# Parameters and first weight tile issued from ScalarE's DMA queue in a hybrid encoder layer

## The edit

The loads of prm and of the first weight tile leave SyncE's program and are issued by ScalarE ahead of everything else that it does. SyncE's first issue is the first row of x, its second the second weight tile. The waits on the semaphores stay as they were.

```diff
@@ SyncE
-            load(prm[:, :], A["prm"], prm_in)
             rows(0)
-            load(wraw[0][:, :], A["wz"][0], wz_in[0])
             load(wraw[1][:, :], A["wz"][1], wz_in[1])
             rows(1)
             load(feat[:, :], A["feat"], filt_in)
@@ ScalarE
+            act.dma_start(prm[:, :], A["prm"]).then_inc(prm_in, 16)
+            act.dma_start(wraw[0][:, :], A["wz"][0]).then_inc(wz_in[0], 16)
             act.wait_ge(const_ready, 1)
             fn(qr[:, :], half[:, 0:2], ACT.Identity)
             act.wait_ge(prm_in, 16)
```

## The program it belongs to

```python
xn = _rmsnorm(x, attn_norm_w)
proj = xn @ w_in
hy, q_lat, kv_lat, k_rope = ...          # columns of proj
y_hy = _hyena(hy, ...)                   # short conv, gating, long convolution
y_mla = _mla(q_lat, kv_lat, k_rope, ...) # latent attention, 8 heads
x = x + concat(_rmsnorm(y_hy), _rmsnorm(y_mla)) @ w_out
x = x + square(relu(_rmsnorm(x) @ w_mlp1)) @ w_mlp2
x = x + sigmoid(x @ w_ple_gate) * _rmsnorm(p_l @ w_ple_proj)
```

## Baseline

| what | value |
|---|---|
| time, median of 3 runs | 507.89 us (507.37 to 508.42) |
| the profiled execution: its own time | 502.72 us |
| its span, slowest core (the others from 498.2 us) | 500.9 us |
| busy: PE / VectorE / ScalarE / GpSimd | 478.2 / 335.3 / 268.0 / 111.4 us |
| moved by DMA | 67.48 MB, mean 135 GB/s |
| granted TensorE clock, mean of each core | 0.990 to 0.996 |

### Its profile

One profiled execution on the slowest core, in us unless ns is written; L12 is line 12 of the kernel. 1 busy time (PEld: TensorE's weight loads), 2 busy tenths in 40 slices (PEclk: granted clock), 3 DMA queues, 4 the chain that ended last, 5 costly groups with the idle time before them and its releaser, 6 DMA issues. The chain is left out here.

```text
span 500.9 us, 7394 instructions; the slowest of 8 cores (498.2 to 500.9 us)
## 1 busy us (share of the span) xinstructions
PE 478.2 (95%) x2918; PEld 406.1 (81%) x2918; DVE 335.3 (67%) x406; ACT 268.0 (53%) x462; POOL 111.4 (22%) x79
## 2 busy tenths in 40 slices
PE   0999999999999999999989999999999999999996
PEld 0687787888899955545445999999999999999996
DVE  2470688825353438899984556666999987676765
ACT  3596542412214579888875021353666666555553
POOL 0000220000000144879793410031322222000000
PEclk9999999999999999999998899999999999999999
DMA  8999711202051200000002910307986998888801
GB/s 201 317 299 263 215 44 41 94 1 84 1 136 75 90 1 0 1 1 2 1 0 58 302 75 2 127 1 237 299 275 209 288 288 260 265 248 266 236 33 52
DMA packets 19226, 67.48 MB, mean 135 GB/s; under 512 B 2583, under 2 KB 3543, under 8 KB 18936
## 3 DMA queue, kind: packets, MB, share of 16 engines
q1 hardware_dynamic: 19192, 67.01, 43.6%
HBM read 66.35 MB, written 0.66 MB: 134 GB/s over the span
## 5 line engine op out<-in xcount | busy, mean ns | idle before, releaser
L1477 DVE TENSOR_TENSOR wsl<-ring,wsh 128x1024 fp32r<-128x1024 f32 x69 | 90.7, 1337 | 22.6 <-ACT wsh L1239 22.4
L1239 ACT ACTIVATE wsh<-ring 128x1024 fp32r<-128x1024 f32 x69 | 72.8, 1057 | 36.5 <-PE ps L911 36.5
L910 PE MATMUL ps<-xwp,wsh 128*128 128x320 f32 x256 | 66.4, 347 | 0.0
L910 PE MATMUL ps<-hidp,wsh 128*128 128x320 f32 x256 | 66.1, 346 | 0.0
L559 PE MATMUL ps<-XH,wh 128*128 128x512 f32 (+1 forms) x192 | 51.0, 375 | 12.2 <-ACT wh L1068 11.4
L911 PE MATMUL ps<-xwp,wsl 128*128 128x160 f32 x256 | 60.4, 236 | 0.0
L911 PE MATMUL ps<-hidp,wsl 128*128 128x160 f32 x256 | 60.4, 236 | 0.0
L1402 POOL TENSOR_TENSOR Y<-Y,prod 128x512 f32<-128x512 f32 (+1 forms) x30 | 48.7, 1638 | 19.9 <-DVE prod L1477 18.4
L559 PEld LDWEIGHTS ps<-XH,wh 128*128 128x128 f32 x192 | 32.6, 192 | 21.1 <-issue 14.2
L911 PEld LDWEIGHTS ps<-xwp,wsl 128*128 128x128 f32 x256 | 48.9, 191 | 0.0
L559 PE MATMUL ps<-XL,wh 128*128 128x512 f32 (+1 forms) x192 | 48.9, 363 | 0.0
(11 more groups left out here) (241 smaller groups left out, 969.1 us busy)
## 6 DMA issues: line engine op xcount, KB each, us to landing
ring<-ring SPq DMA_DIRECT2D x81, 512.0 KB, 5.9
xraw<-xT SPq DMA_DIRECT2D x8, 640.0 KB, 12.0
xtok<-xtok SPq DMA_DIRECT2D x10, 512.0 KB, 8.5
ring<-wz SPq DMA_DIRECT2D x8, 512.0 KB, 9.0
early<-ring SPq DMA_DIRECT2D x3, 512.0 KB, 6.3
wql<-wql SPq DMA_DIRECT2D x1, 1024.0 KB, 5.9
plew<-plew SPq DMA_DIRECT2D x1, 1024.0 KB, 14.2
fmask<-mask SPq DMA_DIRECT2D x2, 384.0 KB, 12.2
```

Of the source, the lines that this page charges most:

```text
L910: mm(out, cols(wsh[i % SPLIT], k, P), moving, start=k0 + k == 0, stop=k0 + k == last)
L1239: fn(wsh[i % SPLIT][:, :], raw_tile(r)[:, :], ACT.Copy).then_inc(ws_hi, 1)
L1477: return V_.tensor_tensor(out, a, b, op)
```

## Timing with the edit

Change in run time: +0.29%.

| | before | changed |
|---|---|---|
| time, median of 20 runs each | 507.46 us | 508.71 us |
| ratio, changed to before (95% interval) | | 1.0029 (1.0016 to 1.0041) |
| span of the profiled execution, slowest core | 500.9 us | 506.4 us |
| the same, when the changed kernel was profiled again | | 502.6 us |
| mean granted TensorE clock of each core | 0.990 to 0.996 | 0.981 to 0.987; again 0.990 to 1.000 |

The account below looks back on a forecast made before the run. The prediction took TensorE to bound the kernel. At its start, +1.38 us for x sharing the engines less 0.44 us for earlier issue gave about +0.9 us, of which +0.7 us was taken: 508.6 us, range 507.0 to 509.7.

Parts of the forecast that it names:

- Whatever moves the first matmul moves the end: Whole kernel: TensorE bounds it, 478.2 of 500.9 us, so a shift of its start moves the end by about as much.
- A second queue makes a load that the start needs late: Loads before 11.4 us: engines already at a 0.79 share, so what one transfer gains by a second queue another loses.
- That x would be the late one, and the cast of the weight tile would follow it at once: Kernel start: x, sharing evenly, ends after nearly all of the tile, about +0.9 us; the weight cast then follows at once.
- the landing of x alone to set the start: Before the first matmul at 11.40 us: the weight tile was there by 10.20 us, so only x's landing sets the start.
- The term for the shared engines: Start of the kernel: x sharing evenly with the first weight tile, +1.38 - 0.44, about +0.9 us.
- The forecast of +0.7 us: Whole kernel: most of the about +0.9 us at the start taken as the loss, giving 508.6 us.
- That the parameters have slack: Start of the kernel: ScalarE first uses the parameters at 8.89 us, so they have slack; no size given.
- The way to the other side: Loads at the start: engines take queues by order of issue, x keeps its lead, only 0.44 us remain, about 507.4 us.
- x issued 0.44 us earlier: Start of the kernel: x takes the parameters' place, issued at 0.74 instead of 1.18 us, 0.44 us earlier.

## Looking back

### Why the prediction was right, and where it was not

The kernel became 0.29% slower (1.0029, interval 1.0016 to 1.0041; a repeat gave 1.0029 again). The main cause: the first weight tile, moved to a second DMA queue behind the parameters, lands later, so the first matmul of a kernel that TensorE bounds runs 1.5 us later (median of the cores 10.92 us before, 12.45 us after, 12.70 us in the repeat).

**Whatever moves the first matmul moves the end: right.** From the first matmul to the end the slowest core took 489.5 us before and 489.6 us in the changed kernel's second profile, and the same within 0.2 us when the parameters or the tile alone were moved. In that second profile each stage began 1.6 to 1.7 us later than before, from the first matmul to the last stage. The 0.29% of the time is about 1.5 us, which is the shift of the start. It holds as long as the loads behind the start keep their times: with the second tile held back too, TensorE began 1.2 us earlier than before and the kernel took 1.0076 of the time.

**A second queue makes a load that the start needs late: right in kind.** The engines gained nothing from it: on the slowest core they moved 2.07 MB from 2 to 11 us, before 2.13 MB. With x ahead of the parameters but all loads in one queue the kernel took 0.9998 (0.9989 to 1.0008) of the time before, so the loss needs the second queue. With the weight tile alone in it, the cast of the first row of x went from 7.85 to 8.96 us in the median and the kernel took 1.0014 (1.0005 to 1.0023) of the time before. There x was the late one, as the prediction had it, but not by even turns with the tile: the parameters, still ahead of x, took turns with the tile, of whose 144 packets 134 were moved from 2 to 5 us against 167 of SyncE's queue, 144 of them the parameters'. No run let the tile and x take turns with no parameters ahead of either, so what that alone would cost is not shown.

**That x would be the late one, and the cast of the weight tile would follow it at once: wrong.** This is the step that failed. The prediction let x share the engines with the tile and left the parameters out, since they have slack. It also took the landing of x alone to set the start, which was so on the slowest core; on four of the eight cores ScalarE had waited for the tile as well, for 0.27 to 1.18 us. But the main part is that the engines moved about one packet of each queue in turn: from 2 to 7 us 175 packets of SyncE's queue and 156 of ScalarE's. The parameters are 128 packets of 456 bytes, which, ahead of the tile, stood opposite the 5,120-byte packets of x. So x was hardly slowed, the cast of x began no later than before (7.52 us in the median, before 7.85), and a tenth of the tile's bytes had been moved at 7 us. The rest of it took turns with the second tile. ScalarE stood idle for 2.5 us between the two casts on the slowest core, and the tile was cast at 11.25 us in the median, before at 9.72. The Trainium skill, DMA: Bandwidth & Descriptors, section Queues, rings and completion order, says that each engine goes round the queues that have work, one packet at a time; the trace agrees that they take turns, with 175 against 156 packets. The Trainium skill puts about 9 to 17 descriptors into a packet there. Here the turns were finer, of about one row (the profile counts each row as a packet): at 9 rows or more to a turn the parameters, 8 rows for each of the 16 engines, would have passed in one.

Two runs show both halves of this. With the parameters no longer ahead of the tile in ScalarE's queue, it was moved whole by 7 us. With the changed order kept but the second tile held back until the first had landed, the first was cast at 8.54 us in the median and TensorE began at 9.72 us, though that kernel took 1.0076 of the time before, since the second tile was then late in its turn.

**The size: too small.** The term for the shared engines, +0.9 us on the start, was worked out for x; the start moved by 1.5 us. No run shows x and the tile in even turns, from which the term was worked out. The forecast of +0.7 us, a discount on it, was half of what was measured. The range of 507.0 to 509.7 us held 508.71 us. That the forecast, 508.6 us, lay so near is luck: it started from 507.89 us, and in the comparison the kernel before took 507.46 us. A loss beyond 0.2%, which came, had been given 0.37, a little less than a change within 0.2% (0.43).

**That the parameters have slack: wrong, and without cost.** Moved alone to ScalarE's queue, they were first used at 7.42 us instead of 2.92, and the cast of x then waited for them, but no later than it had waited for x; the kernel took 0.9986 (0.9970 to 1.0001) of the time before. What they cost in the changed kernel is the place that they take ahead of the tile.

**The way to the other side, engines that serve the transfers in order of issue: not what happens.** The tile was issued at 1.17 us, earlier than before (1.65 us), and was there later. Nor would x issued 0.44 us earlier have shown in the time: with x first and all loads in one queue the time did not change (0.9998).

### What to carry to other kernels

Where the transfer engines are busy, as here, a second queue adds no bandwidth; it changes which loads arrive first, and the queues share by packets and not by bytes. Keep the loads that the first matmul needs in one queue, in the order of need, and put nothing with small packets ahead of one of them, in either queue, while the other moves large packets: that made the tile late in the changed kernel, and x late when the tile alone was moved. The Trainium skill, DMA: Bandwidth & Descriptors, section Rules for kernel authors, says that spreading loads over issuing engines only saves issue time; no run here gained more than its interval from it, and this change lost 0.29% by it.

### What the runs showed of the hardware

- A 57 KB transfer of 456-byte packets was first used at 2.92 us (median of the cores) when it was first in the only queue, at 7.42 us when it ran beside the first row of x, and at 5.07 us when it was first in its queue and the weight tile of 4,096-byte packets ran beside it. A load of small packets is delayed far beyond its share of the bytes.
- The turns are fine. In the changed kernel, on the slowest core, from 3 to 4 us the two queues moved 44 packets each, and from 7 to 8 us 41 and 40. They are not equal throughout: with the parameters alone beside x it was 92 and 82 from 2 to 5 us, and 118 against 51 from 5 to 7 us.
- TensorE's first matmuls are slow at a full granted clock: before, groups of three began 1.07 us apart after the first matmul at 11.40 us, and 0.59 us apart from 20.81 us on, with a granted clock of 1.00 in both stretches. With the second tile held back, a stop of 1.23 us after the first nine came with about 1.1 us more of this slow pace.
- The start of one kernel spreads widely over the cores: in one execution of before the first matmul ran at 9.95 us on one core and at 11.40 us on another. The latest core sets the time, so an average gain at the start need not show: 0.6 us of earlier median start gave no gain in the time when x was put ahead of the parameters in one queue.
- The granted clock of the same program differed from one series of runs to another, on all cores: the changed kernel had 0.967 to 0.990 in 19 of 20 runs of one series and 0.990 to 1.000 in 11 of 12 of another (profiled, slowest span 506.4 against 502.6 us). The kernel before went with it (507.46 and 502.90 us), and the ratio of the times was 1.0029 in both.
